# Tile 1's score maxima moved from the head of the dense stage into its first steps, a longer lead of the products with u, and context rows taken inside the group norm

## The diff under test

Tile 1's `first_stage` (16 rows of scores, their 16 largest values with indices) leaves the head, where two rows stood after every fourth group of one-hots, and runs in dense steps 0 to 3, four rows in each; its routing moves from steps 0 to 6 to steps 4 to 8, and the one-hots of the second quarter start at step 7 and not at step 0. `hidden` runs 5 steps ahead of `back`, not 2, with six buffers for the weighted products and not four; products 2, 3 and 4 are put between the gate groups of the head. Eleven context rows are taken at four places within the group norm of tiles 1 to 4, through a ring of four slots that is free before the end of the group norm; the Gelu over the context's dot products moves ahead of the group norm's square root on ScalarE; six rows fewer are taken after the output projection, and the rest fewer in the stage of the scores.

```diff
--- before.py
+++ after.py
@@ -68,20 +68,21 @@
 RING = 8
 GT, ND = 3, 256
 ETILES = 128
-UB, VB, SBUFS, GRP = 3, 2, 4, 8
+LEAD, BETWEEN = 5, {4: 2, 12: 3, 20: 4}
+UB, VB, SBUFS, GRP = 3, 2, LEAD + 1, 8
 QI = 32
 GROUPS = ND // GRP
 NPART = NKEY // QI
 ROWS = (GT - 1) * 2 * SLOTS
 CR, EXTRA = 4, 3
-WIDE_FROM, WIDE_TO = 126, 238
+NARROW_FROM, WIDE_FROM, WIDE_TO = 126, 138, 238
 
 
 def context_slots():
 
     slots, last, uses, out = 2 * CR, {}, {}, []
     for n in range(2 * SLOTS):
-        k = n % (CR + EXTRA) if n < WIDE_FROM else (n - WIDE_FROM) % slots if n < WIDE_TO else (n - WIDE_TO) % CR
+        k = n % (CR + EXTRA) if n < NARROW_FROM else (n - NARROW_FROM) % CR if n < WIDE_FROM else (n - WIDE_FROM) % slots if n < WIDE_TO else (n - WIDE_TO) % CR
         out.append((k, last.get(k), uses.get(k, 0) + 1))
         last[k], uses[k] = n, uses.get(k, 0) + 1
     return out, [uses[k] for k in range(CR, slots)]
@@ -94,23 +95,26 @@
 
 
 def rows_by(i):
-    return max(0, min(EARLY, (i - 7) * EARLY // 88)) + max(0, min(ROWS - EARLY, (i - 95) * (ROWS - EARLY) // 31))
+    return max(0, min(EARLY, (i - 8) * EARLY // 87)) + max(0, min(ROWS - EARLY, (i - 95) * (ROWS - EARLY) // 31))
 
 
 def groups_by(i):
+    if i < QI:
+        return GROUPS + min(GROUPS, max(0, (i - 6) * 4 // 3))
     return min(NPART * GROUPS, GROUPS + GROUPS * (i // QI) + min(GROUPS, (i % QI + 1) * 8 // 7))
 
 
-FIRST_STEPS = {2: (24, 32)}
-FIRST_CALLS = EXPH + 8
-ROUTE_STEPS = {1: (0, 6), 2: (40, 54)}
+FIRST_STEPS = {1: (0, 4), 2: (24, 32)}
+FIRST_DONE = {1: 4, 2: 4 + 8}
+FIRST_CALLS = FIRST_DONE[2]
+ROUTE_STEPS = {1: (4, 8), 2: (40, 54)}
 ROUTE_AT = 2 * EXPH + 10
 FIN_AT = {104: 0, 108: 1}
 
 N2_TILES = (3, 4, 1, 2)
 OUT_ORDER = [(t, 0) for t in range(1, NT)] + [(t, 1) for t in N2_TILES]
 UNIT_ROWS = {**{l: 2 if l in (0, 1, 7, 10) else 1 for l in range(13)}, 13: 3, 15: 1}
-ROWS_THEN = 8
+ROWS_THEN = 2
 ROUND = 1.5 * 2.0 ** 23
 TWO_PI = (6.28125, 2 * math.pi - 6.28125)
 PI_IN = 3.1415925
@@ -323,7 +327,7 @@
         hbias_0 = at(rkv.offset + 2 * DR, DR)[0:1, :]
 
         hr = Region(ident.offset + P + NT * D, ident.offset + P + NT * D + KD * T)
-        sgel = hr(SBUFS, ND)
+        sgel = [hr(ND) for _ in range(4)] + [tk(ND), tk0(ND)]
         half = lambda v, *dims: v.bitcast(mybir.dt.bfloat16).rearrange("p (a b c) -> p a b c", a=dims[0], b=dims[1], c=dims[2])
         one_j = half(hr(2 * P * GRP // 2), 2, P, GRP)
         one_i = [half(hr(3 * QI * GRP // 2), 3, QI, GRP) for _ in range(2)]
@@ -475,7 +479,7 @@
             sp.wait_ge(S("ld_hy"), 3 * 16)
 
             sp.wait_ge(S("unit_ok"), len(UNITS))
-            sp.wait_ge(S("c_used"), WIDE_FROM - 1)
+            sp.wait_ge(S("c_used"), NARROW_FROM - 1)
             sp.dma_start(g2, a["rwkv_g2"][0]).then_inc(S("ld_g2"), 16)
             sp.dma_start(ftab, a["ftab"]).then_inc(S("ld_tab"), 16)
 
@@ -528,13 +532,13 @@
             sp.wait_ge(S("c_sum"), 1)
             for i in range(VB):
                 load_v(i)
-            for i in range(ETILES):
+            for i in range(ETILES + LEAD):
                 if i + UB < ETILES:
                     sp.wait_ge(S("s_mm"), i + 1)
                     load_u(i + UB)
-                if i >= 2 and i - 2 + VB < ETILES:
-                    sp.wait_ge(S("v_mm"), i - 1)
-                    load_v(i - 2 + VB)
+                if i >= LEAD and i - LEAD + VB < ETILES:
+                    sp.wait_ge(S("v_mm"), i - LEAD + 1)
+                    load_v(i - LEAD + VB)
                 if i == 100:
                     sp.wait_ge(S("x_out"), 32)
                     sp.wait_ge(S("a_ok"), (NPART - 1) * QI)
@@ -1167,7 +1171,7 @@
                     pe.wait_ge(S("gate_ok"), 3)
                 for r in range(2):
                     for c in range(2):
-                        m = pe.matmul(ps[:, 2 * r + c, :], sgel[:, i % SBUFS, P * r:P * r + P], vs[i % VB][:, 512 * c:512 * c + 512],
+                        m = pe.matmul(ps[:, 2 * r + c, :], sgel[i % SBUFS][:, P * r:P * r + P], vs[i % VB][:, 512 * c:512 * c + 512],
                                       start=(i == 0), stop=(i == ETILES - 1))
                 m.then_inc(S("v_mm"), 1)
 
@@ -1195,15 +1199,17 @@
             pe.wait_ge(S("slT_ok"), 2)
             for g in range(GROUPS):
                 gate_group(g)
+                if g in BETWEEN:
+                    hidden(BETWEEN[g])
             ng = GROUPS
-            for i in range(2, ETILES):
+            for i in range(LEAD, ETILES):
                 hidden(i)
-                back(i - 2)
-                while ng < groups_by(i - 2):
+                back(i - LEAD)
+                while ng < groups_by(i - LEAD):
                     gate_group(ng)
                     ng += 1
-            back(ETILES - 2)
-            back(ETILES - 1)
+            for i in range(ETILES - LEAD, ETILES):
+                back(i)
 
 
         @block.scalar
@@ -1456,12 +1462,12 @@
                     own.do(A(gfs[o][:, :, k, :], ps[:, b:b + 2, :], ACT.Copy), S("hg_ok"))
                     ng += 1
                     if o == 0 and k == 0:
+                        act.wait_ge(S("c_used"), SLOTS)
+                        A(dots_c, dots_c, ACT.Gelu).then_inc(S("gelu_ok"), 1)
                         act.wait_ge(S("sq_mean"), 6)
                         own.do(A(KK[:, 0, 0:NLT * HEADS], KK[:, 0, 0:NLT * HEADS], ACT.Sqrt), S("root_ok"))
                 if o == 0:
                     mix_out()
-                    act.wait_ge(S("c_used"), SLOTS)
-                    A(dots_c, dots_c, ACT.Gelu).then_inc(S("gelu_ok"), 1)
             act.wait_ge(S("hy_ok"), 2 + 2 * NLT)
             tile_square(1)
             act.wait_ge(S("gate_mm"), 2)
@@ -1528,7 +1534,7 @@
                 act.wait_ge(S("s_mm"), i + 1)
                 if i >= SBUFS:
                     act.wait_ge(S("v_mm"), i - SBUFS + 1)
-                A(sgel[:, i % SBUFS, :], ps[:, 4 + i % 2, 0:ND], ACT.Gelu).then_inc(S("gel_ok"), 1)
+                A(sgel[i % SBUFS], ps[:, 4 + i % 2, 0:ND], ACT.Gelu).then_inc(S("gel_ok"), 1)
 
             def gates_out(g):
 
@@ -1557,11 +1563,13 @@
                 A(gates[:, d, :], ps[:, 6 + d, 2 * P:3 * P], ACT.Copy).then_inc(S("slT_ok"), 1)
             for g in range(GROUPS):
                 gates_out(g)
-            ng, ne, nr = 2, GROUPS, 4
+                if g in BETWEEN:
+                    gelu_out(BETWEEN[g])
+            ng, ne, nr = LEAD, GROUPS, 4
             for i in range(ETILES):
-                while ng < min(i + 3, ETILES):
+                while ng < min(i + LEAD + 1, ETILES):
                     gelu_out(ng)
-                    while ne < groups_by(ng - 2):
+                    while ne < groups_by(ng - LEAD):
                         gates_out(ne)
                         ne += 1
                     ng += 1
@@ -1829,6 +1837,11 @@
                 mask(n, 0)
                 mask(n, 1)
 
+            def rows_c(k):
+
+                for _ in range(k):
+                    next(crow, None)
+
             def group_norm(lo, hi):
 
                 Yh = Y[:, lo:hi, :].rearrange("p t (h j) -> p (t h) j", j=HD)
@@ -1838,11 +1851,15 @@
                 mu, var = vec["gn_mu"][:, 0:TH], KK[:, 0, 0:TH]
                 bc = lambda v: v.unsqueeze(2).to_broadcast([P, TH, HD])
                 chain(V.tensor_reduce(mu, Yh, AX.X, ALU.add))
+                if lo:
+                    rows_c(2)
                 chain(V.tensor_scalar(mu, mu, 1.0 / HD, None, ALU.mult))
                 chain(V.tensor_tensor(Yh, Yh, bc(mu), ALU.subtract))
                 chain(V.tensor_tensor(Kh, Yh, Yh, ALU.mult))
                 chain(V.tensor_reduce(mu, Kh, AX.X, ALU.add))
                 own.do(V.tensor_scalar(var, mu, 1.0 / HD, GN_EPS, ALU.mult, ALU.add), S("sq_mean"))
+                if lo:
+                    rows_c(3)
                 dve.wait_ge(S("root_ok"), (4 if lo == 0 else 6))
                 chain(V.reciprocal(mu, var))
                 chain(V.tensor_tensor(Yh, Yh, bc(mu), ALU.mult))
@@ -1861,6 +1878,10 @@
                 for t in range(lo, hi):
                     dve.wait_ge(S("g_mm"), t + 1)
                     own.do(V.tensor_tensor(Y[:, t, :], Y[:, t, :], ps[:, t % 2, :], ALU.mult), S("gm_ok"))
+                    if t == 2:
+                        rows_c(3)
+                if lo:
+                    rows_c(3)
 
             def norm2_rows(part, tiles):
 
@@ -2040,7 +2061,7 @@
                     dve.wait_ge(c_here[k], 16 * use)
                     if c >= 2:
                         dve.wait_ge(S("c_used"), c - 1)
-                    slot, dst = (gring_u if c < WIDE_FROM else gring_c)[k], acc_c[c % 2]
+                    slot, dst = (gring_u if c < NARROW_FROM else gring_c)[k], acc_c[c % 2]
                     if e == 0:
                         m = V.scalar_tensor_tensor(junk_c[c % 2], slot, 1.0, h2_c, ALU.mult, ALU.mult, accum_out=dots_c[:, m:m + 1])
                     elif m < 2:
@@ -2123,11 +2144,6 @@
                         pass
```

(14 more changed lines are left out.)

## The program it belongs to

```python
q = (x @ p['peer_wq'][l]).reshape(T, PEER_HEADS, 2, PEER_HALF)
s = jnp.einsum('thpd,phkd->thpk', q, p['peer_keys'][l])
sv, si = lax.top_k(s, PEER_TOPK)
cand = sv[:, :, 0, :, None] + sv[:, :, 1, None, :]
cidx = si[:, :, 0, :, None] * N_KEYS + si[:, :, 1, None, :]
top_s, pos = lax.top_k(cand.reshape(T, PEER_HEADS, PEER_TOPK * PEER_TOPK), PEER_TOPK)
eidx = jnp.take_along_axis(cidx.reshape(T, PEER_HEADS, PEER_TOPK * PEER_TOPK), pos, axis=-1)
gate = jax.nn.softmax(top_s.astype(jnp.float32), axis=-1).astype(h.dtype)
...
act = jax.nn.gelu(jnp.einsum('cd,ced->ce', xc, u_tab[ic]), approximate=False) * gc
return jnp.einsum('ce,ced->cd', act, v_tab[ic])
```

## Where the time went without the edit

| | before |
|---|---|
| time, median of 3 runs | 2450.01 us (2447.83 to 2452.11) |
| the profiled execution: time, span | 2443.55 us, 2441.4 us |
| TensorE busy (share of the span) | 2230.4 us (91%) |
| VectorE busy | 1751.6 us (72%) |
| GpSimd busy | 968.0 us (40%) |
| ScalarE busy | 472.2 us (19%) |
| moved by DMA | 647.03 MB, mean 265 GB/s |

### Profiler output for the unedited kernel

How to read it: one execution, slowest core, us unless ns; L and a number is a source line. 1 busy time by engine, 2 the same in 40 slices (tenths; PEclk the granted TensorE clock), 3 DMA queues, 4 the chain that set the end, 5 groups by cost and what they waited for, 6 DMA issues and landing times.

```text
span 2441.4 us, 44099 instructions
## 1 busy us (share of the span) xinstructions
PE 2230.4 (91%) x18266; PEld 1553.2 (64%) x18266; DVE 1751.6 (72%) x3451; ACT 472.2 (19%) x1014; POOL 968.0 (40%) x775
## 2 busy tenths in 40 slices
PE   6999979687788879999997999999999999998997
PEld 3555547476677744445886777767776677775664
DVE  2121264266788966988898877898999888876867
ACT  3111234134344311012222110000001000000101
POOL 0000000001466623656200056666657777764652
PEclk9999989789898979999995799999999999999999
DMA  8341120511677746889820289999999999999997
GB/s 335 134 172 69 67 89 3 177 40 46 208 257 241 246 164 249 336 333 355 325 88 18 70 316 373 386 381 403 409 369 394 409 409 409 404 395 411 409 409 294
DMA packets 163936, 647.03 MB, mean 265 GB/s; under 512 B 21062, under 2 KB 21958, under 8 KB 158298
## 3 DMA queue, kind: packets, MB, share of 16 engines
q0 software_dynamic: 110592, 402.70, 43.3%
q1 hardware_dynamic: 53146, 241.52, 25.8%
HBM read 635.50 MB, written 8.65 MB: 264 GB/s over the span
## 4 chain that ended last, share of the span: by engine, by line
PE 58%; DVE 14%; DMA 13%; issue 6%; POOL 5%; ACT 3%; SPq 0%; DVEq 0%; POOLq 0%; ACTq 0%
DMA arena<-in_peer_v,arena 9%; PE ps L1159 9%; PE ps L1170 8%; PE ps L617 7%; PE ps L1181 5%; PE ps L1135 5%; POOL arena L2429 2%; DMA arena<-in_peer_u,arena 2%; PE ps L1037 2%; PE ps L1069 2%; PE ps L1108 2%; PE ps L1080 2%; DVE arena L2250 2%; POOL arena L2417 2%; PE ps L621 2%
## 5 line engine op out<-in xcount | busy, mean ns | idle before, releaser
L1170 PE MATMUL ps<-arena 128*128 128x512 f32 x1024 | 465.9, 598 | 23.3 <-DVE arena L2289 23.2
L2429 POOL DMA_INDIRECT arena<-in_peer_u,arena x256 | 341.6, 1334 | 345.2 <-DVE arena L2012 190.8
L1159 PE MATMUL ps<-arena 128*128 128x256 f32 x2048 | 476.8, 387 | 0.0
L1159 PEld LDWEIGHTS ps<-arena 128*128 128x128 f32 x2048 | 389.8, 194 | 68.3 <-issue 19.6
L2429 POOL DMA_INDIRECT arena<-in_peer_v,arena x256 | 301.9, 1179 | 201.7 <-DVE arena L2250 142.5
L2250 DVE SCALAR_TENSOR_TENSOR arena<-arena 128x1024 f32<-128x1024 f32 x252 | 315.8, 1282 | 83.5 <-DMA arena<-in_peer_v,arena 82.7
L2417 POOL DMA_INDIRECT arena<-in_peer_u,arena x128 | 169.2, 1322 | 479.5 <-DVE arena L2012 312.8
L1170 PEld LDWEIGHTS ps<-arena 128*128 128x128 f32 x1024 | 194.3, 191 | 223.3 <-issue 216.5
L2245 DVE SCALAR_TENSOR_TENSOR arena<-arena 128x1024 bf16<-128x1024 f32 x256 | 303.6, 1222 | 41.2 <-DMA arena<-in_peer_u,arena 40.7
L1181 PEld LDWEIGHTS ps<-arena 128*128 128x128 bf16 x3072 | 206.4, 156 | 69.3 <-issue 46.7
L1181 PE MATMUL ps<-arena 128*128 128x32 bf16 x3072 | 209.2, 243 | 22.9 <-DVE arena L2282 22.2
(11 more groups left out here) (373 smaller groups left out, 3021.1 us busy)
## 6 DMA issues: line engine op xcount, KB each, us to landing
arena<-in_uT SPq DMA_DIRECT2D x128, 512.0 KB, 6.8
arena<-in_peer_v SPq DMA_DIRECT2D x128, 512.0 KB, 6.8
arena<-in_w_ada SPq DMA_DIRECT2D x12, 2048.0 KB, 12.8
arena<-in_peer_wq SPq DMA_DIRECT2D x12, 2048.0 KB, 9.4
arena<-in_w_in SPq DMA_DIRECT2D x6, 2048.0 KB, 8.2
arena<-in_w_out SPq DMA_DIRECT2D x4, 2048.0 KB, 10.0
arena<-in_peer_u,arena POOLq DMA_INDIRECT x384, 11.1
arena<-in_peer_v,arena POOLq DMA_INDIRECT x384, 11.3
```

Of the source, the lines that this page charges most:

```text
L1159: m = pe.matmul(ps[:, 4 + i % 2, 0:ND], us[i % UB][:, k, :], hTd[:, k, :], start=(k == 0), stop=(k == KD - 1))
L1170: m = pe.matmul(ps[:, 2 * r + c, :], sgel[:, i % SBUFS, P * r:P * r + P], vs[i % VB][:, 512 * c:512 * c + 512], start=(i == 0), stop=(i == ...
L2429: pool.indirect_dma_start(gring[:, n % RING, :], None, a[("peer_u", "peer_v")[e]][0], bass.IndirectOffsetOnAxis(ap=ids[:, t, m:m + 1], axi ...
```

## Expected

VectorE was taken to pace the dense head, and nearly full engines and DMA (409 GB/s) the middle dense steps. About 12 us from earlier gathers and 8 from the lead and head gave 20 us less: 2430 us, range 2408 to 2450.

## On the chip

The kernel needs nearly the same time, 0.47% more.

The changed kernel took 2459.18 us (median of 11 runs, 2453.09 to 2467.64), the one before 2448.77 us in the same runs: a ratio of 1.0047, 95% interval 1.0033 to 1.0061. It is slower by 10.4 us, where 20 us less had been forecast.

What follows compares the result with a forecast made beforehand.

Steps and rivals of the forecast that it cites:

- the end follows from when the gathers start: Middle of the dense steps: TensorE, VectorE and DMA near full at 409 GB/s, so gathers can hardly go faster.
- the three products with u: Dense head: 20 us less VectorE work, products in TensorE's idle time; step 0 starts 15 to 20 us earlier, 11 us done.
- Gathers that start 10 to 15 us earlier: Tile 1's first gather: maxima still ahead of it, second-quarter one-hots behind it; start 10 to 15 us earlier, worth about 12.
- The one-hots that move behind the first gather: Dense steps: some nine second-quarter groups, at 686 and 558 ns and more, move behind the first gather: about 11 us.
- The 8 us counted for the longer lead: Dense steps: the lead carries TensorE over stalls such as 8 us idle in 2200 to 2300 us, not a full DMA.
- The 3 us charged for the rows in the group norm: Group norm: eleven rows add some 14 us to VectorE, partly in waits; 3 us charged, about as much given back later.
- the strongest danger: Group norm: root waits for Gelu, VectorE's rows for gathers; TensorE 15 us late, dense stage unchanged, 2460 us; slower overall 0.13.

## Review

### Why the prediction was wrong

The forecast was 2430 us, 20 us less than before; the changed kernel took 2459.18 us against 2448.77. The measured outcome has one main cause: the first gather of tile 1 is issued 11.1 us later (1421.9 us against 1410.8), and what follows takes as long as before, 998.8 us against 998.7 from the first gather to the last. Three parts make it up, each read as a length in one trace, of a run with that part alone or of the changed kernel: the context rows in the group norm start the dense stage 7.4 us later, the three products put into its head make the way to the first gather 14.0 us longer, and taking tile 1's maxima out of the head makes it 10.6 us shorter. That adds to 10.8 us.

**That the end follows from when the gathers start was right.** All kernels of this study, with lead 2 or 5 and with or without maxima in the head, took 993 to 1002 us from the first gather to the last, at a mean DMA share of 1.00 and 392 GB/s in the changed kernel (1.00 and 395 before), with stretches of 100 us at 409 to 410 GB/s. That the DMA is what fixes this length is argued and not shown: TensorE was busy for 979.42 us of the 998.70 before. It speaks for the DMA that TensorE was busy for 969.81 us of 998.80 in the changed kernel, 10 us less, at the same length. The Trainium skill, in "DMA: Bandwidth & Descriptors", section "Where 436 GB/s comes from", puts the ceiling of the path into on-chip memory at about 435 GB/s, and for transfers from HBM a lower one of about 358 GB/s; the trace stays below the first and goes above the second, with 409 to 410 GB/s while rows and tables are read from HBM (635.50 MB of it in the whole execution).

**The step that failed: the three products with u were given to TensorE's idle time in the head at no cost, so that step 0 would come 15 to 20 us sooner.** From the first product with u to the first with v the kernel took 86.9 us before and 86.8 us after. The waits in the head, before and then after (who waited for whom: us in total, times, longest):

```profile
PE ps L1181 <- DVE arena L2282: 22.2, 8, 3.8
...
DVE arena L2277 <- PE ps L1181: 3.3, 8, 0.5
```

```profile
PE ps L1185 <- DVE arena L2298: 4.1, 2, 3.2
...
DVE arena L2293 <- PE ps L1185: 21.6, 16, 6.2
```

Before, TensorE waited 22.2 us for VectorE, which had the maxima to do between the one-hots. So the idle time was there because of the very maxima that the change takes out. With the maxima gone TensorE is the limit: it waits 4.1 us, VectorE 21.6 us, and what is put between the groups then adds in full. The chain of waits after (start, length, engine and line, number of instructions) shows a group in the head, a product put behind it, and a product in the dense steps:

```profile
1307.72 1.69 PE ps L1185 x24
1309.41 6.18 PE ps L1163 x16
...
1380.68 3.45 PE ps L1163 x16
```

The product in the head takes 6.18 us of the chain at a granted clock of 0.58; the one in the dense steps takes 3.45 us at 1.00. VectorE cannot work ahead meanwhile, since it may fill only two buffers of one-hots: its longest wait is 6.2 us, a product's length.

With the longer lead and the three products put in alone and the maxima left in the head, TensorE had its waits and the products still cost in full. TensorE's timeline of that run (start, length, instruction, idle before and what ended it; L1182 is gate groups of 24 matmuls, L1160 a product):

```profile
1298.24 6.39 PE L1182 MATMUL ps<-arena 128*128 128x32 bf16 x96 [3.17 <-DVE arena L2287]
1307.17 1.65 PE L1182 MATMUL ps<-arena 128*128 128x32 bf16 x24 [2.53 <-DVE arena L2287]
1308.64 4.85 PE L1160 MATMUL ps<-arena 128*128 128x256 f32 x16
1313.33 4.93 PE L1182 MATMUL ps<-arena 128*128 128x32 bf16 x72
1320.82 6.54 PE L1182 MATMUL ps<-arena 128*128 128x32 bf16 x96 [2.56 <-DVE arena L2287]
```

VectorE takes maxima after every fourth group of one-hots, so TensorE waits ahead of groups 4, 8, 12 and so on (counted from 0). The products stand after groups 4, 12 and 20, one group behind such a wait, where TensorE did not wait. All eight waits stayed (22.1 us against 22.2), VectorE waited 18.0 us for TensorE on top, this stretch grew from 86.9 to 101.0 us and the kernel took 2462.74 us against 2448.32. What a product right ahead of a wait would have cost was not run; each wait but two is 2.4 to 2.6 us and each product here 4.9 to 5.4 us long, so that at best about half of a product would have fitted (an estimate from these rows). With the maxima moved alone the stretch shrank to 69.6 us, and the kernel took 2437.25 us against 2447.6. In the change the two cancel.

**Gathers that start 10 to 15 us earlier would have been right for the moved maxima alone** (10.6 us sooner after the dense stage's first product). The sum had the gain of one part and not the cost of the other.

**The one-hots that move behind the first gather were a gain, but not a free one.** They meet tile 2's maxima in steps 24 to 32, which took 85.4 us and not 75.8. The steps ahead had won as much (147.8 us from the first gather to step 24, against 157.8), so that from the first gather to the last nothing changed. With tile 2's maxima left out of the changed kernel these steps took 72.2 us, and the kernel 2452.66 us.

**The 8 us counted for the longer lead did not come.** With the lead alone the gathers took 996.5 us from first to last, 2.2 us less than before, and the idle TensorE at 2200 to 2300 us stayed (8.1 us before, 8.0 us in the changed kernel, 7.4 us with the lead alone). In the changed kernel TensorE waited there 8.0 us for weighed products and VectorE 34.3 us for rows; products with u that are done sooner do not bring these rows.

**The 3 us charged for the rows in the group norm, to be given back later, were 7.4 us and nothing came back.** The changed kernel without these rows took 2452.72 us against 2459.18. Named as the strongest danger were the Gelu ahead of the root and rows that wait for gathers, with a delay of 15 us and 2460 us in all. The Gelu and the five rows ahead of the root cost only 1.2 us together (the step behind the root starts at 913.59 against 912.42 us). The waits for gathers did come, at half that size; that 2460 us is so near the 2459.18 measured is luck, as the larger cost lay in the head. The delay comes behind the root. VectorE's timeline, in the changed kernel:

```profile
936.08 1.28 DVE L2070 SCALAR_TENSOR_TENSOR arena<-arena 128x1024 f32<-128x1024 f32 x1 [1.82 <-DMA arena<-in_peer_v,arena]
938.90 1.28 DVE L2070 SCALAR_TENSOR_TENSOR arena<-arena 128x1024 f32<-128x1024 f32 x1 [1.53 <-DMA arena<-in_peer_v,arena]
...
965.00 1.28 DVE L2070 SCALAR_TENSOR_TENSOR arena<-arena 128x1024 f32<-128x1024 f32 x1 [9.94 <-DMA arena<-in_peer_v,arena]
```

The first two rows shown are the last in the norm; they wait for their gathers, so VectorE takes the first filter tile at 940.10 us, not 938.07. TensorE's timeline, before and then after:

```profile
940.13 3.70 PE L1023 MATMUL ps<-arena 64*128 64x512 f32 x8 [0.38 <-DVE arena L1694]
945.21 30.80 PE L1037 MATMUL ps<-arena 128*128 128x512 f32 x64 [1.38 <-DVE arena L1694]
```

```profile
942.15 6.80 PE L1027 MATMUL ps<-arena 64*128 64x512 f32 x8 [2.17 <-DVE arena L1702]
950.34 30.65 PE L1041 MATMUL ps<-arena 128*128 128x512 f32 x64 [1.38 <-DVE arena L1702]
...
998.79 1.56 PE L1073 MATMUL ps<-arena 128*128 128x512 f32 x3 [2.63 <-DVE arena L1711]
```

The large products start 5.1 us later (950.34 against 945.21): 2.0 us for the filter tile taken late, and 3.1 us because the eight matmuls after that wait took 6.80 us and not 3.70. A further 2.6 us is lost at 998.79, where TensorE waits for VectorE, which had first to take 24 more rows at the pace of the gathers (the row at 965.00 us is one of them). The kernel before has 24 rows there too, but was done with them at 985.66 us and not at 995.02, and TensorE did not wait. GpSimd's timeline tells why these rows were late:

```profile
940.45 0.94 POOL L2432 DMA_INDIRECT arena<-in_peer_v,arena  x1 [1.03 <-DVE arena L2070]
951.75 1.74 POOL L2432 DMA_INDIRECT arena<-in_peer_v,arena  x1 [10.36 <-DVE arena L2070]
```

GpSimd issues the rows in order through four slots, so it stood 10.36 us until VectorE came back to free one, and no further row was asked for in that time. When only five of the eleven rows were taken in the norm, the filters ran as before, but TensorE then waited 10.78 us behind the 24 rows, and the kernel took 2461.02 us. From 1003 us up to the dense stage over 98% of the chain of waits is TensorE's work, so the delay arrives there nearly in full, and the rows that VectorE is spared later give nothing back.

What stays open: the rows cost 12.4 us when put in alone and 6.5 us when taken out of the changed kernel. With intervals of some 3 to 4 us on either side of each time the two are not clearly different. The trace of the former shows 9.7 us ahead of the dense stage and 3.1 us more between the first and the last gather; whether the latter belongs to the rows or to that one execution was not settled. The way from the start of the group norm to the dense stage varies by itself: 381.8 to 384.5 us in the four traces without these rows, 390.9 to 394.2 us in the three with all eleven, so 7.4 us is one pair of traces in a spread of 6.4 to 12.4 us. The ring was not tried with eight slots in the norm, so its share in the cost is read from the timelines and not shown by a run.

### What to carry to other kernels

Before you count an engine's idle time as free, look at which instruction each wait stands ahead of. Work put one group beside a wait leaves the wait as it is and adds in full; where two engines feed each other through two buffers, it holds the other up as well. Where another part of the same change takes away what the engine waited for, the idle time is gone. Where the last stage takes the same time whatever you do before it, cost every edit by when the first transfer of that stage is issued, and do so for each part of the change by itself: here one part gave 10 us, one beside it took 14, and the third 6 to 12. Before rows are taken earlier on one engine, look at how many slots feed them: here with four slots they came late all the same, and the engine that waited for them passed the wait on.

### What the hardware showed that I had not expected

After a wait of 2.17 us eight matmuls took 6.80 us, and after one of 0.38 us the same eight took 3.70 us in the kernel before. The windows around them, before and then after, give the granted clock (the first number behind the five engines):

```profile
940.10:943.90 3.80, 3.70 (x8) 1.42 (x8) 2.49 (x5) 0.00 (x0) 0.64 (x1) 1.00 0.95 337
```

```profile
942.10:949.00 6.90, 6.80 (x8) 2.30 (x8) 2.49 (x5) 0.00 (x0) 0.00 (x0) 0.54 0.31 114
```

It is the level of 2.4 GHz in the one and nearly all 1.2 GHz in the other: with a wait 1.8 us longer, TensorE lost 4.9 us here. The kernel before falls to the lower level too, but later and for less long: its granted clock is 0.50 from 944.6 to 951.4 us, that of the changed kernel from 942.6 to 956.2 us. The other traces go the same way. With the six rows behind the root this place has 10 to 14 us at 0.50 (three kernels); without them it has 7, 3, 3, 0 and 0 us (five). The time from the group norm to the dense stage follows: among the kernels without any of these rows it is 381.8 and 382.4 us with no fall, 383.5 us with 3 us at 0.50 and 384.5 us with 7 us. That the longer waits bring the clock down is thus borne out by eight traces, but no run changed the waits alone. The Trainium skill, in "TensorE: Matmul & The Clock Gate", section "Part 1: The HAM clock gate (the "warmup" mystery)", says that the slow clock is the default and that activity lifts it; the trace agrees at this place, as TensorE had only short bursts between waits of 1.94, 0.25, 0.69 and 2.17 us ahead of the fall.

In the head TensorE was busy and had the slow clock, which does not go with that sentence as it stands. With the maxima moved alone it was busy for 47.45 us of 50, in 685 mostly small matmuls, at a granted clock of 0.50:

```profile
1300.00:1350.00 50.00, 47.45 (x685) 45.03 (x684) 42.33 (x100) 11.18 (x29) 0.00 (x0) 0.50 0.01 2
```

With the three products between the groups the clock of this stretch was 0.65, and 0.58 to 0.68 within each product: it rose in the later part of each product (from 0.50 to 1.00 at 1314.6 us in the first) and fell again among the groups behind it. So each of the three took 5.2 to 6.2 us of the chain and not 3.45. The groups themselves do not mind: 24 matmuls of a group took 1.69 us at 0.50 in the head and 1.69 us at 1.00 in the dense steps of the kernel before.
